# One expert position's weights outside the ring, and three pieces of work cut smaller

## The edit

The three weights of position 4 (gate, up and down of the fifth expert position) no longer pass through the ring. The gate matrix goes to the buffer of the squares, the up matrix to the rest of that buffer and to the third tile of token rows, the down matrix to the first two tiles of token rows. They are issued after the ring's first 12 loads of the stage, once the list of experts is written; up and down also wait until the token rows have been stored and turned. The ring then carries 45 units per layer instead of 48. Besides, the squares of a norm, four instructions of two column blocks each, become five: the last pair is done as two single blocks. The third token tile's scaling and adding are done in two halves, and TensorE waits for the second half only from column block 4 on.

```diff
+        aside = [[scratch[:, 0:1024], scratch[:, 1024:2048]], [scratch[:, 2048:3072], view(2048, 1024)],
+                 [view(0, 1024), view(1024, 1024)]]
...
-            hold[len(units) + 3 * NE] = (yg_in[NT - 1], 32 * (L + 1))
+            hold[len(units) + 3 * (NE - 1)] = (yg_in[NT - 1], 32 * (L + 1))
...
-                return sorted(set(TILE_OF[4 * o:4 * o + 4]) - set(TILE_OF[:4 * o]))
+                return sorted(set(TILE_OF[4 * o:4 * o + 4]) - set(TILE_OF[:4 * o]) - {FIXED})
...
+            def load_side(L):
+                e = expert(L, FIXED)
+                for n, name in enumerate(("w_exp_gate", "w_exp_up", "w_exp_down")):
+                    w = A[name][L, bass.ds(e, 1)].rearrange("e (p k) n -> p (e k n)", p=P)
+                    if n == 1:
+                        sp.wait_ge(xt_full2, 2 * ROUNDS * L + 2)
+                        sp.wait_ge(tokens_out, 16 * NT * (L + 1))
+                    if n == 1:
+                        for i in range(2):
+                            sp.dma_start(aside[n][i], w[:, 1024 * i:1024 * (i + 1)]).then_inc(side_in, 16)
+                    else:
+                        sp.dma_start(scratch[:, 0:UNIT] if n == 0 else view(0, UNIT), w).then_inc(side_in, 16)
...
             for u in range(len(units)):
+                if u - 3 * FIXED in moe_first:
+                    load_side(moe_first.index(u - 3 * FIXED))
                 load(u)
...
+                        if p == FIXED:
+                            w.append([h.rearrange("p (k n) -> p k n", k=k // 2) for h in aside[n]])
+                            continue
...
+                    if FIXED in TILE_OF[4 * o:4 * o + 4] and n == 0:
+                        pe.wait_ge(side_in, 64 * (L + 1))
...
-                for k in range(4):
-                    act.wait_ge(x_ready, 8 * (n + 1) - 6 + 2 * k)
+                for a, b in ((0, 2), (2, 4), (4, 6), (6, 7), (7, 8)):
+                    act.wait_ge(x_ready, 8 * n + b)
...
-                    act.activation(sq[:, 2 * k:2 * k + 2, :], xT[:, 2 * k:2 * k + 2, :], ACT.Square).then_inc(sq_ready, 1)
+                    act.activation(sq[:, a:b, :], xT[:, a:b, :], ACT.Square).then_inc(sq_ready, 1)
...
-                    act.activation(yrow[t][0], yrow[t][0], ACT.Copy, scale=rt[:, 6, 24 + t:25 + t]).then_inc(yw_ready, 1)
+                    for a, b in ((0, D),) if t < NT - 1 else ((0, D // 2), (D // 2, D)):
+                        act.activation(yrow[t][0][:, a:b], yrow[t][0][:, a:b], ACT.Copy, scale=rt[:, 6, 24 + t:25 + t]).then_inc(yw_ready, 1)
...
-                    v.wait_ge(yw_ready, NT * L + t + 1)
-                    v.scalar_tensor_tensor(out=yrow[t][0], in0=yrow[t][1], scalar=rt[:, 6, 27 + t:28 + t], in1=yrow[t][0],
-                                           op0=ALU.mult, op1=ALU.add).then_inc(ys_ready, 1)
+                    for i, (a, b) in enumerate(((0, D),) if t < NT - 1 else ((0, D // 2), (D // 2, D))):
+                        v.wait_ge(yw_ready, (NT + 1) * L + t + i + 1)
+                        v.scalar_tensor_tensor(out=yrow[t][0][:, a:b], in0=yrow[t][1][:, a:b], scalar=rt[:, 6, 27 + t:28 + t],
+                                               in1=yrow[t][0][:, a:b], op0=ALU.mult, op1=ALU.add).then_inc(ys_ready, 1)
...
-                            if c == 0:
-                                pe.wait_ge(ys_ready, 4 * L + t + 2)
+                            if c == 0 or c == 4 and t == NT - 1:
+                                pe.wait_ge(ys_ready, 5 * L + t + 2 + c // 4)
```

More of the change, by code:

```diff
@@ L293, in build @@
         f_w = sem("f_w"); f_gu = sem("f_gu"); f_cb = sem("f_cb"); f_sg = sem("f_sg"); f_hid = sem("f_hid")
-        f_y = sem("f_y"); f_yused = sem("f_yused"); f_zero = sem("f_zero"); f_step = sem("f_step"); experts_set = sem("experts_set"); spill_done = sem("spill_done")
+        f_y = sem("f_y"); f_yused = sem("f_yused"); f_zero = sem("f_zero"); f_step = sem("f_step"); experts_set = sem("experts_set"); side_in = sem("side_in"); spill_done = sem("spill_done")
         yt_ready = sem("yt_ready"); yd_ready = sem("yd_ready"); out_y = sem("out_y")
@@ L390, in build @@
             down_units(ROUNDS - 1)
-            assert len(units) == moe_first[L] + 3 * NE
+            assert len(units) == moe_first[L] + 3 * (NE - 1)
         head_items = []
@@ L427, in load, with expert @@
                     L, p = src[3:5]
[L428 to L431, removed]
+                    ap = ap[L, bass.ds(expert(L, p), 1)].rearrange("e (p k) n -> p (e k) n", p=P)
                 sp.dma_start(slot(u)[:, 0:n].rearrange("p (k n) -> p k n", k=k), ap).then_inc(slot_in[u % RING], 16)
+            def expert(L, p):
+                if (L, p) not in chosen:
+                    sp.wait_ge(experts_set, L + 1)
+                    chosen[L, p] = sp.value_load(expert_at[0:1, p:p + 1], min_val=0, max_val=NE - 1)
+                return chosen[L, p]
+            def load_side(L):
[10 more added lines that the diff above has]
+                        sp.dma_start(scratch[:, 0:UNIT] if n == 0 else view(0, UNIT), w).then_inc(side_in, 16)
             chosen = {}
@@ L490, in norm @@
                 for k in range(KC):
-                    if k % 2 == 0:
-                        pe.wait_ge(sq_ready, 5 * n + k // 2 + 1)
+                    if k % 2 == 0 or k == KC - 1:
+                        pe.wait_ge(sq_ready, 6 * n + (k // 2 + 1 if k < KC - 1 else 5))
                     q = k % 4
@@ L495, in norm @@
                 ins.then_inc(ms_full, 1)
-                pe.wait_ge(sq_ready, 5 * n + 5)
+                pe.wait_ge(sq_ready, 6 * n + 6)
                 mm(ps[6][:, 0:TOK], mean_ones[:, 32:32 + P], rstd[:, :], True, True).then_inc(ms_full, 1)
@@ L898, in experts_of @@
                     for p in TILE_OF[4 * o:4 * o + 4]:
+                        if p == FIXED:
+                            w.append([h.rearrange("p (k n) -> p k n", k=k // 2) for h in aside[n]])
+                            continue
                         u = unit_at[L, n, p]
                         arrived(pe, u)
-                        w.append(slot(u).rearrange("p (k n) -> p k n", k=k))
+                        whole = slot(u).rearrange("p (k n) -> p k n", k=k)
+                        w.append([whole[:, 0:k // 2, :], whole[:, k // 2:k, :]])
+                    if FIXED in TILE_OF[4 * o:4 * o + 4] and n == 0:
+                        pe.wait_ge(side_in, 64 * (L + 1))
                     return w
@@ L919, in gates_ups @@
                                 ins = mm(ps[n][32 * q:32 * q + 32, 0:FE], xgT[:, o % 2, k, 32 * q:32 * q + 32],
-                                         w[q][:, k, :], k == 0, k == KC - 1)
+                                         w[q][k // 4][:, k % 4, :], k == 0, k == KC - 1)
                         ins.then_inc(gu_full, 1)
@@ L937, in down @@
                                 ins = mm(ps[5 + half][32 * q:32 * q + 32, :], hidT[:, o % 2, f, 32 * q:32 * q + 32],
-                                         w[q][:, f, half * 512:(half + 1) * 512], f == 0, f == 1)
+                                         w[q][f][:, 0, half * 512:(half + 1) * 512], f == 0, f == 1)
                         ins.then_inc(yp_full, 1)
@@ L948, in combine @@
                     bank = [ps[c] for c in COMBINE]
-                    pe.wait_ge(ys_ready, 4 * L + 1)
+                    pe.wait_ge(ys_ready, 5 * L + 1)
                     pe.wait_ge(ya_ready, R + ROUNDS)
@@ L978, in experts @@
                 down(ROUNDS - 1)
-                state["u"] += 3 * NE
+                state["u"] += 3 * (NE - 1)
                 combine()
```

## The program it belongs to

```python
h = modulate(rmsnorm(x, norm_ffn[i]), mod[:, 3], mod[:, 4])
x = x + mod[:, None, 5] * moe(h, ...)

def moe(h, w_router, b_router, wg, wu, wd):    # 16 experts in 4 groups, 2 chosen per token
    ...
    hid = jax.nn.silu(jnp.einsum("td,edf->tef", x, wg)) * jnp.einsum("td,edf->tef", x, wu)
    hid = hid * combine[..., None].astype(hid.dtype)
    y = jnp.einsum("tef,efd->td", hid, wd)
```

## Where the time went without the edit

| what | value |
|---|---|
| median of 3 runs | 1359.49 us (1351.39 to 1360.41) |
| the profiled execution | 1354.65 us, span 1353.0 us |
| TensorE matmul busy | 1204.2 us, 89% |
| VectorE, ScalarE busy | 371.7 us (27%), 314.9 us (23%) |
| read from memory, written | 370.96 MB, 27.96 MB |
| on the chain that ended last: matmuls of the one helper | 64% |
| on that chain: down weights of experts landing in the ring | 7% |

### Profiler output for the unedited kernel

How to read it: one execution, slowest core, us unless ns; L and a number is a source line. 1 busy time by engine, 2 the same in 40 slices (tenths; PEclk the granted TensorE clock), 3 DMA queues, 4 the chain that set the end, 5 groups by cost and what they waited for, 6 DMA issues and landing times.

```text
span 1353.0 us, 24570 instructions
## 1 busy us (share of the span) xinstructions
PE 1204.2 (89%) x10356; PEld 690.7 (51%) x10356; DVE 371.7 (27%) x1134; ACT 314.9 (23%) x703; POOL 124.0 (9%) x191
## 2 busy tenths in 40 slices
PE   4788998789998999899879999999899986699976
PEld 1345554447885554555437643455455445464534
DVE  1345111340004422611131123431531115641113
ACT  1141111231124522111123212320411114411113
POOL 3001010210000000111120000000011120011101
PEclk8698999999999999899999999999899998899998
DMA  8999999893327875789988215962779989249993
GB/s 319 408 405 420 395 409 415 319 353 109 112 94 274 286 284 192 264 323 382 413 302 320 97 64 196 345 267 93 303 260 381 418 357 383 105 166 349 385 410 139
DMA packets 89130, 389.55 MB, mean 288 GB/s; under 512 B 10392, under 2 KB 38540, under 8 KB 52152
## 3 DMA queue, kind: packets, MB, share of 16 engines
q1 hardware_dynamic: 70560, 335.04, 63.7%
q0 software_dynamic: 17888, 52.64, 10.9%
q10 hardware_dynamic: 568, 0.23, 0.1%
HBM read 370.96 MB, written 27.96 MB: 295 GB/s over the span
## 4 chain that ended last, share of the span: by engine, by line
PE 69%; DMA 15%; DVE 6%; issue 3%; SPq 3%; ACT 3%; POOL 1%; ACTq 0%; POOLq 0%; DVEq 0%
PE bank L451 64%; DMA sb_ring<-in_w_exp_down 7%; DMA sb_ring<-in_w_ada 3%; SPq L432 3%; PE bank L908 2%; DMA slot_out<-sb_arena,sb_homes 2%; DMA sb_arena<-slot_out,sb_slots 2%; DVE sb_xT L1902 1%; POOL sb_arena L2045 1%; DMA sb_arena<-token_rows,sb_rows 1%; PE bank L926 1%; DMA slot_out<-sb_arena 1%; DMA sb_arena<-in_b_ada 0%; PE bank L847 0%; PE bank L959 0%
## 5 line engine op out<-in xcount | busy, mean ns | idle before, releaser
L451 PE MATMUL bank<-sb_ring,sb_arena 128*32 128x256 f32 (+1 forms) x6432 | 452.5, 429 | 41.7 <-DMA sb_ring<-in_w_exp_up 18.8
L451 PEld LDWEIGHTS bank<-sb_ring,sb_arena 128*32 128x32 f32 x6432 | 219.2, 111 | 239.4 <-issue 141.5
L451 PE MATMUL bank<-sb_ring,sb_hT 128*128 128x256 f32 x624 | 142.1, 390 | 6.0 <-ACT sb_hT L1160 6.0
L451 PEld LDWEIGHTS bank<-sb_ring,sb_hT 128*128 128x128 f32 x624 | 121.7, 196 | 27.7 <-issue 9.7
L451 PE MATMUL bank<-sb_ring,sb_cond 128*2 128x512 f32 x768 | 103.8, 667 | 13.2 <-DMA sb_ring<-in_w_ada 12.8
L451 PE MATMUL bank<-sb_arena 128*128 128x128 f32 (+8 forms) x600 | 106.6, 328 | 9.6 <-DVE sb_arena L1792 5.7
L451 PEld LDWEIGHTS bank<-sb_arena 128*128 128x128 f32 (+1 forms) x600 | 82.5, 195 | 30.9 <-DVE sb_arena L1792 8.5
L451 PE MATMUL bank<-sb_arena,sb_ring 128*128 128x384 f32 (+2 forms) x288 | 93.9, 501 | 3.0 <-DVE sb_arena L1644 2.1
L1858 DVE TENSOR_TENSOR sb_arena<-sb_arena,bank 128x256 f32<-128x256 f32 x40 | 16.9, 422 | 284.9 <-PE bank L451 284.9
L451 PE MATMUL bank<-sb_hT,sb_ring 128*128 128x384 f32 x256 | 82.9, 486 | 0.0
L451 PEld LDWEIGHTS bank<-sb_arena,sb_ring 128*128 128x128 f32 (+1 forms) x288 | 49.1, 178 | 44.0 <-issue 17.5
(11 more groups left out here) (310 smaller groups left out, 994.0 us busy)
## 6 DMA issues: line engine op xcount, KB each, us to landing
sb_ring<-in_w_ada SPq DMA_DIRECT2D x96, 1024.0 KB, 8.9
sb_ring<-in_w_exp_gate SPq DMA_DIRECT2D x64, 1024.0 KB, 9.0
sb_ring<-in_w_exp_up SPq DMA_DIRECT2D x64, 1024.0 KB, 12.5
sb_ring<-in_w_exp_down SPq DMA_DIRECT2D x64, 1024.0 KB, 17.3
sb_ring<-in_w_mlstm_in SPq DMA_DIRECT2D x12, 1024.0 KB, 12.1
token_rows<-sb_arena POOLq DMA_DIRECT2D x12, 512.0 KB, 4.5
slot_out<-sb_arena POOLq DMA_DIRECT2D x9, 512.0 KB, 8.6
sb_ring<-in_w_mlstm_out SPq DMA_DIRECT2D x4, 1024.0 KB, 7.8
```

Source lines behind the costliest of these rows:

```text
L451: return pe.matmul(out, lhsT, rhs, start=first, stop=last)
```

## On the chip

Slower: a run takes 0.68% more time than it did.

The changed kernel took 1367.25 us (median of 11 runs, 1360.5 to 1371.22) against 1358.27 us before (11 runs): a ratio of 1.0068, 95% interval 1.0046 to 1.009. It is about 9 us slower. The profiled execution took 1362.79 us, its span is 1361.0 us.

The account below looks back on a forecast made before the run. Weight traffic was taken to set the expert stage's end. Gains of 13 us there, 3 us from single squares and 3 us from halved rows made 19 us off 1359.5, predicting 1340 us, range 1328 to 1352.

Parts of the forecast that it names:

- Where the DMA engines had time to spare: Layer 1's expert stage, 560 to 580 us: engines busy only 0.57 and 0.63, about 8 us unused, which 3 MB could fill.
- The price of filling it: First token rows in the expert stage sharing DMA engines with the moved weights: about 1 us lost a layer.
- The gain at the end of the stage: Late down weight's queue shrinks by 7.9 us of traffic; gain capped at about 4.8 us, counted 4 each in layers 1-3.
- Layer 0: Expert stage of layer 0: engines already busy all the time (1.01 at 423 GB/s), so a gain of only 1 us.
- The smaller pieces: Single last squares in eight or nine norms save 3 us; halved row work in four layers saves 3 us.
- The way to the other side: Moved 3 MB delay first token rows every layer, late weight's slot frees no sooner: near 1363 us; over 1% slower 0.05.

## Afterwards

### Why the prediction was wrong

The main cause: the three weights are issued in the same 2.4 us as the gather that fetches round 1's token rows, and this gather then needs 9.0 to 9.9 us to land in layers 1 to 3, where it needed 4.4 to 4.7 us before. TensorE stands idle for 2.6, 3.7 and 4.6 us behind round 0, where it had not waited for these rows before. With nothing changed but that the weights' issue waits for the gather, the kernel fell from 1367.25 to 1351.43 us. There the gather landed in 4.2 to 4.5 us. The place of the weights alone cost 12.5 us; the smaller squares and row pieces alone gained 3.8 us.

- **Where the DMA engines had time to spare.** The prediction read 8 us of unused DMA time between 560 and 580 us in layer 1, and that the new places would fill it. They did: the share rose from 0.57 and 0.63 to 0.99 and 0.89.
- **The price of filling it: the step that failed first.** The prediction put "about 1 us" a layer on token rows that share the engines with these weights, and forecast a net gain of 4 us in each of layers 1 to 3. The price was 2.7, 4.2 and 5.6 us on the start of round 1, against a round 0 at full clock, and 1.5 us more because round 1's gates ran slower behind the long waits in layers 2 and 3. Over the three layers' stages, from the issue of this gather to the first gather of output rows, that came to 383.2 us against 372.6, a loss of 10.6 us where a gain of 12 had been forecast. Layer 0 of the kernel before had shown the landing time under load, 9.41 us. What was missing is the time to cover it: round 0's gates and ups take 7.11 us, and in layer 3 after the change the gather was issued at 1201.51 us, 2.3 us after they had begun, so only 4.8 us of its 9.43 were hidden. The Trainium skill, "DMA: Bandwidth & Descriptors", section "Issuing engines are not separate DMA queues", says that copies started from different engines run on the same 16 DMA engines and interleave. The trace agrees: the gather is issued by GpSimd and the weights by SyncE, and the gather took 9.0 to 9.9 us beside them, 4.2 to 4.5 us when they waited for it.
- **The gain at the end of the stage: the step that failed second.** The prediction took a late down weight's landing, 23.63 us after its issue, for a queue that would be 7.9 us shorter with 3 MB less in it, and counted up to 4.8 us a layer. But what stood ahead of that weight was mostly its own batch: in layer 1 eight loads of 1 MB went out together between 644.69 and 650.29 us, as a round let go of their slots, this one the last of them, and at the 421 to 429 GB/s of the windows from 665 to 675 us eight such loads take about 20 us (an estimate from these figures). The last load of that batch took 22.0 us in the changed kernel and still 23.1 us when the three weights were not loaded at all. That kernel took 1350.65 us, hardly less than the 1351.43 us with them loaded behind the rows; round 7's down began 23.4 us after that round's gates, against 24.4 us before, and the three stages took 369.3 us, 3.3 us less than before and only 1.6 us less than the kernel with the smaller pieces alone. So the 3 MB were not what the late rounds waited for. The time that they freed became idle DMA time just ahead of the batch: in the changed kernel the DMA share was 0.35 at 615 to 620 us and 0.66 at 640 to 645 us, where it had been 1.01 and 1.03, as nothing more could be issued until a round freed a slot. The batch itself went out 0.8 us after round 7's gates began (642.67 us); before, it was 0.5 us (644.69 against 644.15). The ring hands out its slots at the rounds' pace, and a lead won early lasts only until the next slot that a round still holds. That the slots set the late rounds' time is argued from these issues and landings; no run freed them earlier.
- **Part of the small gain there went to the clock.** In the changed kernel the downs of rounds 7 and 8 ran together in 8.77 us behind a wait of 2.58 us, with a granted clock of 0.66 between 665 and 670 us; before they were two of 3.64 us, 7.28 us together, at 1.00.
- **Layer 0.** The prediction left 1 us there because the engines were always busy (1.01 at 423 GB/s). The gather took 9.36 us after and 9.41 before, and 9.2 and 9.3 us with the smaller pieces alone and with the three weights not loaded: in this layer the weights changed nothing for it, the engines being full either way.
- **The smaller pieces.** It counted 6 us for single squares and halved rows. The two alone gave 3.8 us, with an interval of about 2 to 8 us: the right sign, and the size is not contradicted.
- **The way to the other side.** It had named the delay of the first token rows, with a late weight whose slot comes free no sooner, as the strongest rival, with 1363 us and a chance of 0.05 for a loss over 1%. The mechanism was this one, in layers 1 to 3, and what happened is a loss of 0.68%, to 1367.25 us. The chances were set as if the loss were unlikely, though the rows to price it were there.

### What to carry to other kernels

A gap in DMA traffic just ahead of a stage can be what keeps a small, urgent transfer short; before it is filled with bulk loads, look for what is issued in it and how much compute covers it, and let the bulk wait for the urgent one to land. In a ring that is released in order, as here, buffers for a few units beside it can win a lead that lasts only to the next slot still in use: before counting early bytes as time at the stage's end, look at when a late load was issued and what was issued with it.

### What was not expected of the hardware

A wait of TensorE cost more than itself. Behind the 3.72 us wait in layer 2, which ended at 996.45 us, the granted clock was 0.69 in the window from 995 to 1000 us, and behind the 4.64 us in layer 3, which ended at 1210.98 us, it was 0.50, 1.2 GHz, from 1210 to 1215 us; the same turn of token rows took 1.53 and 1.97 us instead of 1.09. Behind layer 1's 2.63 us it stayed at 1.09 us. In layer 0, with the three weights not loaded, a wait of 3.01 us was followed by a turn of 1.97 us; with the smaller pieces alone, one of 2.90 us by a turn of 1.09 us and gates of 8.42 us instead of 7.11.

```profile
995.00:1000.00 5.00, 3.15 (x22) 2.24 (x26) 0.69 (x1) 0.98 (x2) 0.99 (x1) 0.69 1.02 428
...
1210.00:1215.00 5.00, 3.62 (x22) 2.69 (x26) 0.69 (x1) 0.98 (x2) 0.99 (x1) 0.50 1.03 419
```

These are windows of the changed kernel: start and end, us, the busy us (count) of TensorE's matmuls, its weight loads, VectorE, ScalarE and GpSimd, the granted clock, the DMA share and GB/s. In layers 2 and 3 the two waits, 8.4 us together, put off the end of round 1's gates by 4.2 + 5.6 + 1.5 = 11.3 us against layer 3 before.
